# Token blocks of 384, 384 and 272 columns, a 16-column pooling halo, and another order at the first and last tiles of two norms

**Profile.** One profiled execution on the slowest core, in us unless ns is written; L12 is line 12 of the kernel. 1 busy time (PEld: TensorE's weight loads), 2 busy tenths in 40 slices (PEclk: granted clock), 3 DMA queues, 4 the chain that ended last, 5 costly groups with the idle time before them and its releaser, 6 DMA issues.

```text
span 2618.3 us, 39451 instructions; the slowest of 8 cores (2614.7 to 2618.3 us)
## 1 busy us (share of the span) xinstructions
PE 2521.9 (96%) x14004; PEld 1212.2 (46%) x14276; DVE 1217.9 (47%) x2168; ACT 717.0 (27%) x1215; POOL 271.3 (10%) x329
## 2 busy tenths in 40 slices
PE   6999999999999999999999999989999999999997
PEld 3444454444444444444444445444444444544443
DVE  3546317333653632633473552373338444145336
ACT  3123234211421223511241222251114122324112
POOL 2111101010011100010010100101001110100000
PEclk9999999999999999999999999999999999999999
DMA  9679525575795644468595872545757665354452
GB/s 124 99 129 164 90 42 70 91 97 77 149 146 73 81 76 66 65 87 108 90 182 79 134 103 55 82 57 81 98 76 175 86 78 72 65 83 65 65 70 75
DMA packets 306066, 242.25 MB, mean 93 GB/s; under 512 B 7874, under 2 KB 288706, under 8 KB 305844
## 3 DMA queue, kind: packets, MB, share of 16 engines
q0 software_dynamic: 286816, 190.48, 54.4%
q1 hardware_dynamic: 19060, 49.23, 5.8%
HBM read 399.67 MB, written 24.06 MB: 162 GB/s over the span
## 4 chain that ended last, share of the span: by engine, by line
PE 83%; DVE 7%; issue 5%; ACT 2%; DMA 2%; DVEq 0%; POOL 0%; ACTq 0%; POOLq 0%
PE ps L349 83%; DVE R L386 3%; DVE R L383 2%; ACT T L369 1%; DMA ring<-w_ff 1%; DMA B<-x_p 1%; PE ps L357 1%; DVE mv L378 1%; ACT xctm L369 0%; DVE stat L666 0%; DVE sm L376 0%; ACT B L369 0%; ACT sm L369 0%; DVE B L372 0%; DVE sm L487 0%
## 5 line engine op out<-in xcount | busy, mean ns | idle before, releaser
L349 PE MATMUL ps<-T,ring 128*128 128x512 bf16 (+1 forms) x6906 | 1301.0, 338 | 18.9 <-ACT T L369 8.6
L349 PEld LDWEIGHTS ps<-T,ring 128*128 128x128 bf16 x7040 | 590.9, 98 | 666.5 <-issue 22.2
L369 ACT ACTIVATE ftmp<-ps 128x512 f32<-128x512 f32 (+1 forms) x640 | 316.9, 513 | 1227.5 <-PE ps L349 1218.3
L349 PE MATMUL ps<-ring,B 128*128 128x512 bf16 x2653 | 594.4, 380 | 13.1 <-DVE sm L487 4.2
L372 DVE TENSOR_TENSOR B<-ftmp,ps 128x512 bf16<-128x512 f32 (+1 forms) x560 | 321.7, 584 | 475.9 <-ACT ftmp L369 277.5
L349 PEld LDWEIGHTS ps<-ring,B 128*128 128x128 bf16 x2720 | 263.4, 98 | 322.8 <-issue 16.8
L349 PE MATMUL ps<-B,ring 128*128 128x512 bf16 (+1 forms) x1878 | 371.6, 336 | 2.4
L372 DVE TENSOR_TENSOR ftmp<-ftmp,ps 128x512 f32<-128x512 f32 x160 | 93.5, 584 | 393.3 <-PE ps L349 393.3
L349 PE MATMUL ps<-ring,T 128*128 128x512 bf16 x1061 | 242.7, 383 | 18.9 <-DMA ring<-w_in 6.7
L349 PEld LDWEIGHTS ps<-B,ring 128*128 128x128 bf16 x1920 | 163.0, 97 | 181.4
L328 POOL DMA_DIRECT2D ring<-w_in x128 | 112.6, 882 | 821.0 <-PE ps L349 774.8
(11 more groups left out here) (90 smaller groups left out, 868.6 us busy)
## 6 DMA issues: line engine op xcount, KB each, us to landing
ring<-w_in POOLq DMA_DIRECT2D x112, 512.0 KB, 8.6
ring<-w_ff POOLq DMA_DIRECT2D x64, 512.0 KB, 14.8
ring<-w_ff POOLq DMA_DIRECT2D x32, 1024.0 KB, 11.3
ring<-w_in POOLq DMA_DIRECT2D x16, 1024.0 KB, 10.2
hx<-R SPq DMA_DIRECT2D x17, 512.0 KB, 4.8
R<-hx SPq DMA_DIRECT2D x17, 512.0 KB, 5.7
ring<-w_proj_a POOLq DMA_DIRECT2D x16, 512.0 KB, 14.1
R<-x_p SPq DMA_DIRECT2D x16, 512.0 KB, 5.7
```

What stands on the lines that cost most here:

```text
L349: ins = e.matmul(o, l, r, start=st, stop=sp_)
L369: return S.add("act", lambda e: e.activation(out=out, in_=in_, func=func, **kw), reads, writes)
```

**Old kernel.**

| | before |
|---|---|
| median of 3 runs | 2619.88 us |
| the profiled execution, its own time | 2619.82 us |
| its span, slowest core | 2618.3 us (all cores 2614.7 to 2618.3) |
| TensorE matmuls busy | 2521.9 us, 96% |
| TensorE weight loads busy (beside the matmuls) | 1212.2 us, 46% |
| VectorE busy | 1217.9 us, 47% |
| ScalarE busy | 717.0 us, 27% |
| GpSimd busy | 271.3 us, 10% |
| granted TensorE clock, mean by core | 0.992 to 0.994 |
| chain that ended last | TensorE 83%, VectorE 7%, issue 5%, ScalarE 2%, DMA 2% |

**Task.**

```python
proj = x @ w_in                                   # (T, 9216)
u, v, bg, cg, xb, xc, gates = split(proj)         # each 1024, gates 3 * 1024
vn = layer_norm(v)
ha = u * (tril(w_s) applied within chunks of 128 to vn + b_s)
z  = cg * xb
hb = bg * (conv_b + sum(conv_w[k] * z[t - 2 + k] for k in range(3)))
hc = ((trailing mean over 2/4/8/16 positions of xc) - xc) @ w_pool * pool_scale
merged = sum_i sigmoid(gate_i) * (branch_i @ w_proj_i)
h   = layer_norm(ALPHA * x + merged @ w_o)
out = layer_norm(ALPHA * h + relu(h @ w_ff1) ** 2 @ w_ff2)
```

**Modification.** The first pass uses blocks of 384, 384 and 272 columns (the last has tiles 6 and 7 and the 16 sample tokens), the second keeps 512 and 512. Block-wise work on VectorE and ScalarE follows, with the samples' part of a block in instructions of its own where its operands differ. The pooling's matmul on the previous tile has 16 columns where it had 128. In the first step the norm of a tile is added right behind its statistics. At the end of LN1 the transposes, the last tile's sum, and the squares of the first feed-forward groups are added in another order, and 7 feed-forward groups (6 in the second pass) stand ahead of the last transposes where 5 stood.

```diff
-WT = [(0, 512), (512, 512), (PT, SP_)]
+WT_S = [(0, 384), (384, 384), (768, 256 + SP_)]
+WT_P = [(0, 512), (512, 512)]
+HALO = 16
...
     def wt_tiles(w):
-        return list(range(4 * w, 4 * w + 4)) if w < 2 else [8]
+        if cur["NTI"] == 9:
+            return list(range(3 * w, 3 * w + 3))
+        return list(range(4 * w, 4 * w + 4))
...
                 a1_proj(i, early.get(i))
+                a1_norm(i)
                 if i == 2:
                     transpose_bf(4, xb[:, 4, :], XB[4])
-                if i > 0:
-                    a1_norm(i - 1)
...
-            a1_norm(8)
...
+        def b_conv(c, w, t0, n, parts, f, bbg):
+            for (a0, m, zsrc, zb_) in parts:
+                fa = ftmp[:, f, a0:a0 + m]
+                act(fa, zsrc(0), AF.Identity, [zb_, cst], [ftb[f]], bias=pv(l, PV_CB, c), scale=pv(l, PV_CW0, c))
+                for k3 in (1, 2):
+                    dve_stt(fa, zsrc(k3), pv(l, PV_CW0 + k3, c), fa, ALU.mult, ALU.add,
+                            [zb_, ftb[f], cst], [ftb[f]])
+            dve_tt(hv[:, c, t0:t0 + n], ftmp[:, f, 0:n], pcols(bbg, 0, n), ALU.mult,
+                   [ftb[f], bank[bbg]], [HB[(c, w)]])
...
                     if not first_tile:
-                        mms.append((o, prev[0][:, cc * 128:(cc + 1) * 128], bands[:, g * 3 + 2, :],
+                        mms.append((ps[:, bd * 512 + cc * 128: bd * 512 + cc * 128 + HALO],
+                                    prev[0][:, cc * 128:(cc + 1) * 128], bands[:, g * 3 + 2, 0:HALO],
                                     False, True))
...
-        for t in range(NTI):
+        for t in range(last):
             wo(t)
             if t >= 1:
                 ln1.scale(t - 1)
                 ln1.half(t - 1)
             if t >= 3:
                 ln1.to_T(t - 3)
-            if t < last:
-                ln1.center(t)
-                ln1.root(t)
+            ln1.center(t)
+            ln1.root(t)
+        bl = wo_mm(last)
+        ln1.to_T(last - 3)
...
-        ff1_group(0, 0, 0, AG)
+        later = []
+        ff1_group(0, 0, 0, AG, later)
+        ff1_group(0, 1, 0, AG, later)
+        ln1.to_T(last - 2)
+        wo_sum(last, bl)
+        ln1.scale(last - 1)
+        ln1.half(last - 1)
         ln1.center(last)
         ln1.root(last)
-        ln1.to_T(last - 2)
-        ff1_group(0, 1, 0, AG)
+        later.pop(0)()
+        ff1_group(0, 2, 0, AG, later)
+        ln1.to_T(last - 1)
         ln1.scale(last)
+        ff1_group(0, 3, 0, AG, later)
         ln1.half(last)
-        ff1_group(0, 2, 0, AG)
-        ln1.to_T(last - 1)
-        ff1_group(0, 3, 0, AG)
-        ff1_group(0, 4, 0, AG)
+        for f1p in later:
+            f1p()
+        n1 = 7 if has_s else 6
+        for j in range(4, n1):
+            ff1_group(0, j, 0, AG)
         ln1.to_T(last)
-        for j in range(5, 8):
+        for j in range(n1, 8):
             ff1_group(0, j, 0, AG)
```

More of the change, by code:

```diff
@@ L288, in build_nc @@
     vnb = zsfb
+    cur = {"NTI": 9, "WT": WT_S}
     state = {"bank": 0, "slot": 0, "ft": 0, "stg": 0, "small": 0, "zb": 0, "xc": 0, "dt": 0}
@@ L420, in wt_tiles, with w_of @@
     def wt_tiles(w):
-        return list(range(4 * w, 4 * w + 4)) if w < 2 else [8]
+        if cur["NTI"] == 9:
+            return list(range(3 * w, 3 * w + 3))
+        return list(range(4 * w, 4 * w + 4))
+    def w_of(i):
+        return i // 3 if cur["NTI"] == 9 else i // 4
     def bank_bf(b):
@@ L593, in conv_state @@
                          [bank[bz], bank[bz + 1]], [zsbb])
-    cur = {"NTI": 9, "WT": WT}
     fold = {}
@@ L633, in build_nc @@
         NTI = 9 if has_s else 8
-        cur["NTI"], cur["WT"] = NTI, (WT if has_s else WT[:2])
+        cur["NTI"], cur["WT"] = NTI, (WT_S if has_s else WT_P)
         new_layer = LayerConsts(l + 1) if (p == NPASS - 1 and l + 1 < DEPTH) else None
@@ L748, in build_nc @@
                     f = ft_next()
[L749 to L762, removed]
+                    tl = wt_tiles(w)
+                    np128 = len([i for i in tl if i < 8])
+                    mms = [(pcols(bs_, (i - tl[0]) * 128, 128), xh[:, i, c * 128:(c + 1) * 128], WsT[:, g, :],
+                            True, True) for i in tl if i < 8]
+                    if 8 in tl:
+                        mms.append((pcols(bs_, np128 * 128, SP_), xh[:, 8, c * 128:(c + 1) * 128], WsS[:, g, :],
+                                    True, True))
+                    pe_group(mms, [XH[i] for i in tl] + [lcst], [bank[bs_]])
+                    dve_stt(ftmp[:, f, 0:np128 * 128].rearrange("p (j t) -> p j t", j=np128),
+                            pcols(bs_, 0, np128 * 128).rearrange("p (j t) -> p j t", j=np128),
+                            pv(l, PV_LNVG, c),
+                            Bias2[:, c:c + 1, :].to_broadcast([128, np128, 128]),
+                            ALU.mult, ALU.add, [bank[bs_], lcst, cst], [ftb[f]])
+                    if 8 in tl:
+                        dve_stt(ftmp[:, f, np128 * 128:np128 * 128 + SP_], pcols(bs_, np128 * 128, SP_),
+                                pv(l, PV_LNVG, c), Bias2s[:, c:c + 1].to_broadcast([128, SP_]),
                                 ALU.mult, ALU.add, [bank[bs_], lcst, cst], [ftb[f]])
@@ L846, in build_nc @@
                     act(ftmp[:, f, 0:n], pcols(bcg, 0, n), AF.Copy, [bank[bcg]], [ftb[f]])
[L847 to L856, removed]
-                        else:
[L858 to L866, removed]
@@ new lines, in build_nc @@
+                    m = min(n, PT - t0)
+                    zi = state["zb"] % 3
+                    state["zb"] += 1
+                    dve_tt(zbuf[:, zi, 2:2 + m], ftmp[:, f, 0:m], pcols(bxb, 0, m), ALU.mult,
+                           [ftb[f], bank[bxb]], [zbb[zi]])
+                    if w > 0:
+                        zp, mp = prev_z
+                        dve_copy(zbuf[:, zi, 0:2], zbuf[:, zp, mp:mp + 2], [zbb[zp]], [zbb[zi]])
+                    elif p == 0:
+                        S.add("dve", lambda e, zi=zi: e.memset(zbuf[:, zi, 0:2], 0.0), (), [zbb[zi]])
+                    else:
+                        dve_copy(zbuf[:, zi, 0:2], zcar[:, c, :], [zcb], [zbb[zi]])
@@ new lines, in build_nc @@
+                    if t0 + m == PT:
+                        if p == 0:
+                            dve_copy(zcar[:, c, :], zbuf[:, zi, m:m + 2], [zbb[zi]], [zcb])
+                        else:
+                            dve_copy(zsf[:, c, SP_:SP_ + 2], zbuf[:, zi, m:m + 2], [zbb[zi]], [zsfb])
+                    prev_z = (zi, m)
+                    parts = [(0, m, (lambda k3, zi=zi, m=m: zbuf[:, zi, k3:k3 + m]), zbb[zi])]
+                    if m < n:
+                        dve_tt(zsb[:, c, :, 2], ftmp[:, f, m:n], pcols(bxb, m, n - m), ALU.mult,
@@ L867, in build_nc @@
                                [ftb[f], bank[bxb]], [zsbb])
                         dve_copy(zsf[:, c, 0:SP_], zsb[:, c, :, 2], [zsbb], [zsfb])
-                        item = (c, w, t0, n, (lambda k3, c=c: zsb[:, c, :, k3]), zsbb, f, bbg)
-                    b_conv(item)
+                        parts.append((m, SP_, (lambda k3, c=c: zsb[:, c, :, k3]), zsbb))
+                    b_conv(c, w, t0, n, parts, f, bbg)
                     if p == 0 and w == 0:
@@ L959, in c_pool @@
             pe_group(mms, rd, [bank[bd], bank[bd + 1]])
-            w = i // 4 if i < NT128 else 2
+            w = w_of(i)
             act(hv[:, :, c0:c0 + n], ps[:, bd * 512:(bd + 2) * 512].rearrange("p (c t) -> p c t", c=8)[:, :, 0:n],
@@ L970, in wo, with wo_mm, wo_sum @@
         def wo(i):
+            wo_sum(i, wo_mm(i))
+        def wo_mm(i):
             c0, n = tile_cols(i)
-            w = i // 4 if i < NT128 else 2
+            w = w_of(i)
             b = xstat_project(i, wslots, [MG[(j, w)] for j in range(8)], lambda kc, c0=c0: mg[:, kc, c0:c0 + 128])
+            return b
+        def wo_sum(i, b):
             acc, accb = ln1.small(i)
@@ L984, in f1_unit, with ff1_group @@
             return f1[(gq, jp)]
-        def ff1_group(gq, j, w, AG):
+        def ff1_group(gq, j, w, AG, later=None):
             t0, n = cur["WT"][w]
@@ L995, in ff1_group, with product @@
             act(ftmp[:, f, 0:n], pcols(bb, 0, n), AF.Relu, [bank[bb]], [ftb[f]])
-            dve_tt(av[:, j, t0:t0 + n], ftmp[:, f, 0:n], pcols(bb, 0, n), ALU.mult,
-                   [ftb[f], bank[bb]], [AG[(j, w)]])
+            def product():
+                dve_tt(av[:, j, t0:t0 + n], ftmp[:, f, 0:n], pcols(bb, 0, n), ALU.mult,
+                       [ftb[f], bank[bb]], [AG[(j, w)]])
+            if later is None:
+                product()
+            else:
+                later.append(product)
         if p == 0:
```

**Effect.** Change in run time: -1.5%.

The changed kernel takes 2581.49 us (median of 4 runs; the profiled execution 2581.84 us, its slowest core's span 2580.3 us), where the kernel before took 2619.83 us beside it. The ratio is 0.9853 with a 95% interval of 0.983 to 0.9875: 38 us less, 1.5%. One run of each kernel, 2936.94 us of the changed one and 2807.09 us of the one before, was in a slower state of the chip and isn't in the ratio. The forecast was 2570 us in 2552 to 2592.

The account below looks back on a forecast made before the run. The prediction took TensorE, busy 96% of the span, as the bound, through the distance between matmul starts. Blocks 27, halo 7, LN1 11 and first norm 5 sum to 50 us less: 2570 us, range 2552 to 2592.

Parts of the forecast that it names:

- A wide matmul adds about 3 ns to its columns, a 16-column one costs 25 ns; 27 us for the blocks: First-pass token blocks: 384, 384 and 272 columns take about 441 ns a triple instead of 455; 1792 triples give 27 us.
- Halo: 7 us: Pooling's matmuls on the previous tile: 240 of 128 columns become 16 wide, 57 to 25 ns each, saving 7 us.
- First norm: 5 us: First norm: two 2.5 us waits for a normalised tile's bank, within 7.5 us of such waits, go; 5 us saved.
- VectorE and ScalarE follow without setting the pace there: Block-wise work: VectorE at 47% and ScalarE at 27% busy would not limit TensorE; no loss was put in the sum.
- End of LN1 (the norm behind the `w_o` product): half of the 22.5 us of waits, 11 us: End of LN1: delayed products and more groups cover half of TensorE's waits for bf16 copies and copies into T, 11 us.
- The strongest way to the other side: Held PSUM banks and VectorE's 4.4 us a tile double LN1's waits: 40 us lost, 2626 us; slower by over 2%: 0.01.

**Why the forecast was near, and where its sum was off.**

The main cause of the measured outcome is that the 16 sample tokens no longer form a block of 16 columns in the first pass. One matmul on each of the three blocks (512, 512 and 16 columns) took 457 ns together, on 384, 384 and 272 columns they take 441, measured as 7.31 and 7.06 us for 16 such triples; there are 1792 triples, so this is worth 28 us in the stages' pace. With the blocks alone changed the kernel took 2596.3 us against 2620.7, 24.4 us less, and with everything else of the change alone 2606.1, 14.6 us less.

- **"A wide matmul adds about 3 ns to its columns, a 16-column one costs 25 ns; 27 us for the blocks": right.** 116 ns for 272 columns and 162 for 384 were measured, 2 to 3 ns above their columns. With blocks of 512, 384 and 144 the same 441 ns a triple were measured, so for this pace neither evenness nor a width above 144 matters. Not all of the blocks' gain is pace, though: the six later feed-forward stages fell by 8.8 us where their 384 triples give 6.1 at this pace. The other 2.7 us lie at the ends of the stages; the sum didn't have them, they make up for part of what it missed below, and their cause was not looked for. The Trainium skill, "TensorE: Matmul & The Clock Gate", section "Wait — 56ns, not 53.3ns?", states N ÷ 2.4 GHz plus about 2.5 ns between starts at the full clock and a floor of about 25 ns however small N is; the traces here agree, with 215.8 ns at 512 columns (1.727 us for eight) and 25 ns at 16.
- **"Halo: 7 us" (the pooling's matmul on the previous tile, 16 columns instead of 128): right.** The pooling stages of both passes fell by 6.4 us for 240 matmuls, 27 ns each. In the traces a pair of 128-column matmuls is 56 + 56 ns, the new pair 55 + 26 ns.
- **"First norm: 5 us" (each tile normalised right behind its statistics): right,** 5.2 us in that stage on the median core (63.7 to 58.4; 4.2 in the run that left the blocks as they were), on cores that differ by 4 us in it before, and TensorE's wait for normalised tiles fell from 7.5 to 1.8 us.
- **"VectorE and ScalarE follow without setting the pace there": this step failed in one place that the sum did not have.** Between the halves of the convolution in the first pass stands the fold (the product of the pooling weights), whose matmuls wait for PSUM banks until VectorE has made the products of the last two blocks. The last block was 16 columns, and its chain of ScalarE and VectorE operations short; it is now 256 prompt columns and 16 samples, one chain behind the other, 4.5 us from the start of the first product (204.31) to the end of the last (208.81). In the fold of layer 0 TensorE waits 1.38 us for the middle block's product and 2.96 us for the last block's, where it waited 0.45 and 0.15. The two folds took 15.3 us, where they took 8.7: 6.6 us given back. With the two ScalarE operations of a block put ahead of VectorE's, the folds fell by 2.1 us together and the kernel by nothing (2582.3 us against 2581.8). The waits cost a second time by the clock: behind the fold the next half of the convolution takes 42.4 us on cores that keep the full clock and up to 44.1 on cores that don't, as on 7 of 8 cores in layer 1 of the changed kernel. Busy shares of 48% and 28% say nothing on such a seam.
- **"End of LN1 (the norm behind the `w_o` product): half of the 22.5 us of waits, 11 us": this is the term of the sum that was mis-sized; it measured about 3 us.** Between the kernel with the blocks alone and the whole change, the first pass's LN1 stages fell by 6.0 us in the two layers and the second pass's rose by 3.3; compared only among cores that spent equally long at the lower clock it is 5.5 less and 2.5 more, again 3 us. With the old order back in the second pass the kernel took 2578.2 us instead of 2581.8. Two things were not seen. Of the 22.5 us, 8.6 are two waits of 4.3 us in the second pass, ahead of the first feed-forward group, for a copy into `T` that stands on ScalarE behind VectorE's backlog; they come before anything that the change moves, and the longest of them is 4.3 to 4.6 us in every kernel measured. 2.5 us more of them weren't of LN1 at all, but of the first tiles of the kernel (1.27 and 1.26 us). And ScalarE works in order: the new order puts the last tile's squares, the copy of the tile before and the last root behind two ReLUs that wait for TensorE. In the second pass, where TensorE has just stood for 4.3 us and its first 16 matmuls run at the lower clock, VectorE then idles for 6.9 us and the transposes wait another 1.6. The wider groups of the second pass (512 columns, 1.73 us, instead of 384, 1.29 us) don't explain its loss alone: with blocks of 512 in the first pass as well, the new order still gained 2.5 and 3.1 us there. Why the passes differ stays open beyond that.

With these, 27 + 7 + 11 + 5 = 50 becomes 24.4 (blocks alone, with the folds' loss, the LN1 stage and the stages' ends in it) + 6.4 + 3 + 5.2 = 39, and 38.3 were measured. The 24.4 hides two errors that partly cancel, 6.6 us lost in the folds and some us won at the stages' ends, so that term came out near 27 by some luck; the 8 us missing in LN1 is the sum's real error. The strongest way to the other side, LN1's waits doubled and banks late in every block, did not come: the merges and the feed-forward stages show no wait for a bank in their pace, and the banks came late in one place only, the fold.

With the blocks alone changed the first pass's LN1 stages did not get shorter (74.9 us in both layers, 74.8 and 74.9 before), though they hold 128 of the triples, worth 2 us. On the kernel before 5 of the 16 stages (8 cores, 2 layers) had the longer spell at the lower clock, with the blocks alone 14, and a longer spell costs about 1.2 us there; that accounts for part of the 2 us. On the slowest core TensorE's waits for the bf16 copies were 14.4 us in all there, 11.3 before, so some of the gain turned into waiting; how much was not separated.

**What to carry to other kernels.**

On a kernel that TensorE bounds, price matmuls by the distance between starts, and look for the narrow ones: a small remainder was best put into a block with others here, and down to 144 columns the widths made no difference to the pace. Then walk the seams where the widened block's results are awaited at once, since the chain of operations that empties its PSUM banks has grown as well. And before crediting a reordering with a share of a wait, find which queue holds the awaited instruction and whether it stands behind or ahead of what is moved; the same order gained in one pass here and lost in the other.

**What the runs showed of the hardware that was not expected.**

A wait of TensorE can cost twice. These are windows of the kernel before and of the kernel after around the 4.3 us wait in the second pass's LN1 (window, busy us of PE, PEld, DVE, ACT, POOL with counts, granted clock, DMA share, GB/s):

```profile
1088.80:1093.10 4.30, 0.00 (x0) 0.03 (x1) 3.98 (x8) 3.26 (x5) 2.63 (x3) 1.00 0.25 25
1093.10:1096.40 3.30, 3.30 (x9) 1.15 (x9) 2.07 (x4) 2.22 (x5) 0.00 (x0) 0.52 1.15 170
1097.00:1100.40 3.40, 3.35 (x18) 1.51 (x16) 2.20 (x4) 2.06 (x5) 0.00 (x0) 1.00 1.17 146
```

```profile
1068.70:1072.00 3.30, 3.30 (x9) 1.07 (x10) 2.00 (x4) 0.88 (x1) 0.00 (x0) 0.50 1.15 168
1072.00:1074.80 2.80, 2.80 (x9) 1.06 (x8) 0.00 (x0) 0.60 (x1) 0.00 (x0) 0.61 1.17 148
```

After standing still for 4.3 us the engine was granted 0.52 of its clock, the lower of its two levels (1.2 GHz), and eight matmuls of 512 columns took 3.30 us where they take 1.73. On the slowest core of the kernel after it came back later than on that of before, and 16 such matmuls took 6.18 us (1068.63 to 1074.81) where they take 3.45. How long the lower clock lasts differs between cores of one run: the kernel with the old order in the second pass took 66.6 us in that stage on its slowest core, which had the longer spell, and 65.6 on the median core. So in layer 0 the order's own share of the second pass's loss is the 1.7 us between 68.2 and 66.6, both with the long spell, and the rest of the 2.4 between the medians lies within what the clock adds or spares. Between 80 and 2500 us of the span the median core was at the lower level for 20.5 us in the kernel before, 27.3 in the kernel after, 30.7 with the two ScalarE operations of a block first (no gain in time though its folds were shorter) and 13.7 with blocks of 512, 384 and 144. The Trainium skill, the same page, section "What's actually happening", states that the clock is released by activity and falls back after idleness; the rows agree, and the price here is 1.6 us on top of a wait of 4.3 on the kernel before, 2.7 on the slowest core of the kernel after.
